# The merge of the branches begins with gate products, with the head means behind them and the variances one branch later

## The chip, the cores and the metric

One core of one Trainium2 chip. The metric is the device time of one execution in microseconds, the median of the runs. The kernel is one launch; the whole computation, two layers, is one instruction program for each engine.

## The reference, cut to what matters

Each layer feeds one input projection to four branches (A: gated convolution, B: neighbourhood attention, C: grouped attention, D: two RWKV passes over chunks of tokens). Branch D is read out with a normalisation over each head of 64 channels, and the four branches are merged by sigmoid gates computed from the layer's input `h`:

```python
def rwkv_readout(ys, bonus, lg, g2, ln_w, ln_b):
    y = ys[0] + ys[1]
    mean = jnp.mean(y, axis=-1, keepdims=True)
    var = jnp.mean(jnp.square(y - mean), axis=-1, keepdims=True)
    y = (y - mean) * lax.rsqrt(var + LN_X_EPS) * ln_w + ln_b
    y = y + bonus[0] + bonus[1]
    return y * (jax.nn.sigmoid(lg) @ g2)

def merge_branches(h, ys, w_branch, w_gate, b_gate, w_o):
    gates = jax.nn.sigmoid(h @ w_gate + b_gate)
    acc = gates[..., :D_MODEL] * (ys[0] @ w_branch[0])
    for i in range(1, N_BRANCH):
        acc = acc + gates[..., i * D_MODEL:(i + 1) * D_MODEL] * (ys[i] @ w_branch[i])
    return acc @ w_o
```

After the merge comes an output projection, a normalisation with a residual, and a gated feed-forward network with its own normalisations. Layer 0 treats 512 tokens (context and latent), layer 1 gives an output for 256 latent tokens only, so that its merge works on tiles half as wide.

## The kernel before, in words

Activations lie transposed: a tile is 128 channels by 512 tokens (256 in layer 1). Each large product is made of three single products, with the weights and the activations split into a high and a low part (`whi`, `wlo`; `project`, L1919 to L1921): one output tile of a gate takes 8 steps of 3, that is 24 products. The high part is cut by ScalarE (L928), the low part by VectorE (L1359), one half block of weights ahead of the products by a fixed distance.

The order of TensorE's work is one list of jobs, `job_list`, the same for every engine: `bank_plan` gives each job one of the eight PSUM banks (a pair of banks to the kinds in `PAIRED`) in the order of the list, and a job may start when the bank's last owner has been emptied. Every engine's program is written out by hand in this order; engines wait for each other by semaphores (`filled` waits for a job's products, `emptied` waits until its bank has been read).

The end of branch D's second pass in a layer is a loop over chunks with the modulation products between its steps (L1966, L1974, and ScalarE's copy L941), then jobs `y1` (L2267) and `y23` (L2279, L2283), which VectorE adds to `YB` (L1769 for `y1`, two instructions for each of two pairs of heads `p`; L1777 for `y23`, one for each). VectorE has three low parts of weights (L1359) to make ahead of these additions.

Then comes the merge:

- `mean`: for each `p`, TensorE multiplies `YB[:, 6 + p]` by a matrix that sums over each head (L2290, waits for `y23` to be added), VectorE subtracts the mean (L1782), ScalarE squares the result (L1264).
- A loop over `J` = 0 to 3 (pairs of output tiles) and in it over branches `i` in `GATE_ORDER` = (2, 0, 1, 3). For branches 2 and 3 TensorE first makes two gate tiles (`gate`, 2 x 24 products), ScalarE takes their sigmoid (L1282). For branches 0 and 1 the gates were computed earlier and come back from memory into `GB` (L869); ScalarE takes their sigmoid in place (L1273). For each branch there are then two tiles of `br`, the branch's own projection (L2309, 4 instructions for each tile), which VectorE multiplies with the gate (L1808) and adds to `ACC` (L1811).
- `READOUT` places the rest of branch D's readout in this loop: at (0, 2), behind the products of branch 2, the sums of squares `var` (L2316) with ScalarE's `roots` (Ln L1255, Exp L1258); at (0, 1) the products `g2` (L2322) with VectorE's `readout` (L1789, L1790, L1792). Branch 3 of `J` = 0 is the first to need the readout.

GpSimd's queue starts the transfers: once `y23` is done, `WB` for the first `J` (the weights of `br`, L864), the saved gates `GB`, the next `WB` after the last has landed, and the residual `X` (L876).

ScalarE has its functions in table sets. `preload_act_table_set(ROOT_TABLE)` loads the set `natural_log_exp_and_others` by name; where a function is not in the set that is loaded, a load (`ACT_TABLE_LOAD`) is put ahead of it. `roots` of before names no set:

```python
def roots():
    for p in range(2):
        s = filled(act, ("var", l, p))
        act.activation(RO[:, 2 + p, c0:c1], s[:, c0:c1], ACT.Ln, ...)
        emptied(act, ("var", l, p))
        act.activation(RO[:, 2 + p, c0:c1], RO[:, 2 + p, c0:c1], ACT.Exp, scale=-0.5)
```

Of the kernel before, what the change touches and what calls it, by code (L numbers as in the profile page):

```python
# [17 lines left out]
ALU = mybir.AluOpType  # L18
ACT = mybir.ActivationFunctionType
# [34 lines left out]

GATE_EARLY, GATE_ORDER = (0, 1), (2, 0, 1, 3)
GATE_TILES = [(2 * J + x, i) for J in range(4) for i in GATE_EARLY for x in range(2)]
READOUT = {(0, 2): "var", (0, 1): "g2"}
SHIFTS = [6, 2, 3, 4, 5, 0, 1]
ACT_Z = [t for t in range(ZT) if t % 2 == 0 or t == Z_NQ + 1]
DVE_Z = [t for t in range(ZT) if t not in ACT_Z]  # L60
# [147 lines left out]
def job_list():  # L208

    jobs = []  # L210
    for l in range(LAYERS):
        jobs += [("ss", l, 0)] + FILL.get(("gap", l, 0), [])
        for q in range(4):
            jobs += FILL.get(("start", l, q), [])
        for n, t in enumerate(Z_ORDER):
            jobs += [("z", l, t)]

            jobs += [(k, l, i) for k, at in (("qss", 5), ("qsw", 14), ("vt", 17)) if n == at for i in range(3)]
        n = len(attention_units(l))
        for i in range(0, n + 2, 2):  # L220
            if i < n:
                jobs += [("S", l, i), ("S", l, i + 1)]
            if i >= 2:
                jobs += [("T", l, i - 2), ("T", l, i - 1)]
            if i // 2 == PREP_STEP[l]["low0"]:
                jobs += [("wl", l, 0, 0), ("al", l, 0, 0), ("kss", l, 0, 0), ("kss", l, 0, 1)]
            if i // 2 == PREP_STEP[l]["low1"]:
                jobs += [("wl", l, 0, 1), ("al", l, 0, 1)]
            jobs += [("gate", l) + t for t in gates_in_step(l, i // 2)]
            jobs += FILL.get(("att", l, i), [])  # L230
            if i >= 2:
                jobs += [("PV", l, i - 2), ("PV", l, i - 1)]
        for d in range(2):
            jobs += [(k, l, d, p) for p in range(2) for k in ("LM1", "ln")]
            jobs += [("bon", l, d, p) for p in range(2)]
            jobs += [("tok", l, d, "v", p) for p in range(2)]
            for n, z in enumerate(LEVELS):
                jobs += [(k, l, d, z, p) for k in ("sx", "tt") for p in range(2)]
                jobs += LEVEL_EXTRA(l, d, n)
                jobs += [("sy", l, d, z, p) for p in range(2)]  # L240
            jobs += [("tt", l, d, 2 * LEVELS[-1], p) for p in range(2)]
            jobs += [(k, l, d, p) for k in ("u0", "at") for p in range(2)]
            for c in range(NCH):
                extra = FILL.get(("chunk", l, d, c), [])
                if c:
                    jobs += [("cu", l, d, c)] + [j for j in extra if j[0] == "mod"]
                if c < NCH - 1:
                    jobs += [("ch", l, d, c)] + [j for j in extra if j[0] == "modt"]
            jobs += [(k, l, d, p) for k in ("y1", "y23") for p in range(2)]
        jobs += [("mean", l, p) for p in range(2)]  # L250
        for J in range(4):
            for i in GATE_ORDER:
                kinds = ("br",) if i in GATE_EARLY else ("gate", "br")
                jobs += [(k, l, j, i) for k in kinds for j in (2 * J, 2 * J + 1)]

                jobs += [(READOUT[J, i], l, p) for p in range(2) if (J, i) in READOUT]
        jobs += [("wo", l, j) for j in range(8)]
        jobs += [("ss", l, 1)] + FILL.get(("gap", l, 1), [])
        jobs += [("ss", l, 2)] + FILL.get(("gap", l, 2), [])
        for j in range(FT):  # L260
            jobs += [("up", l, j, 0), ("up", l, j, 1)]
        jobs += [("down", l, j) for j in range(8)]
        jobs += [("ss", l, 3)] + FILL.get(("end", l, 0), [])
    return {name: g for g, name in enumerate(jobs)}
# [91 lines left out]
def build(nc, a, out):  # L356
    ctx = ExitStack()
    with ctx:
# [70 lines left out]
        def K(name, n=P):  # L429
            return con[:, CON[name]:CON[name] + n]  # L430
# [176 lines left out]
        def filled(eng, name):  # L607

            eng.wait_ge(mm_done, done_at(name))
            return bank(name)  # L610

        def frees(name):

            return bank_free[RELEASE[name][0]]

        def emptied(eng, name):

            eng.wait_ge(frees(name), RELEASE[name][1])
# [273 lines left out]
        def _(act):  # L892
# [106 lines left out]
            for l in range(LAYERS):  # L999
# [250 lines left out]
                        split_until(half_no(("gate", l, 0, GATE_ORDER[0])) + SPLIT)  # L1250

                def roots():
                    for p in range(2):
                        s = filled(act, ("var", l, p))
                        act.activation(RO[:, 2 + p, c0:c1], s[:, c0:c1], ACT.Ln, bias=eps[:, 1:2], scale=1.0 / HD)\  # L1255
                           .then_inc(frees(("var", l, p)), 1)
                        emptied(act, ("var", l, p))
                        act.activation(RO[:, 2 + p, c0:c1], RO[:, 2 + p, c0:c1], ACT.Exp, scale=-0.5)\  # L1258
                           .then_inc(ln_root, 1)


                for p in range(2):
                    emptied(act, ("mean", l, p))
                    act.activation(RO[:, p, c0:c1], YB[:, 6 + p, c0:c1], ACT.Square).then_inc(ln_sq, 1)  # L1264

                for J in range(4):
                    for i in GATE_ORDER:
                        for j in (2 * J, 2 * J + 1):
# [11 lines left out]
                            elif J:  # L1280
                                act.wait_ge(gated, added(l, j - 2, GATE_ORDER[3]))
                            act.activation((rs, rt)[j % 2][:, c0:c1], s[:, c0:c1], ACT.Sigmoid, bias=b)\  # L1282
                               .then_inc(frees(("gate", l, j, i)), 1)
                        if READOUT.get((J, i)) == "var":
                            roots()
                    for j in (2 * J, 2 * J + 1):
# [55 lines left out]
        def _(dve):  # L1342
# [110 lines left out]
            for l in range(LAYERS):  # L1453
# [322 lines left out]
                            v, s = v[:, ::-1, :, :], s[:, :, :, ::-1]  # L1776
                        dve.tensor_tensor(v, v, s, ALU.add).then_inc(frees(("y23", l, d, p)), 1)  # L1777

                for p in range(2):
                    y = YB[:, 6 + p, c0:c1]  # L1780
                    s = filled(dve, ("mean", l, p))
                    dve.scalar_tensor_tensor(y, s[:, c0:c1], -1.0 / HD, y, ALU.mult, ALU.add)\  # L1782
                       .then_inc(frees(("mean", l, p)), 1)

                def readout():
                    for p in range(2):
# [7 lines left out]

                for J in range(4):
                    for i in GATE_ORDER:
                        for j in (2 * J, 2 * J + 1):
                            if i in GATE_EARLY:
                                gt = GB[:, i, j, c0:c1]
# [72 lines left out]
        def _(pe):  # L1872
# [10 lines left out]
            def done(ins):  # L1883
                count[0] += 1
                ins.then_inc(mm_done, 1)
# [127 lines left out]
            for l in range(LAYERS):  # L2013
# [270 lines left out]
                                                 LM1[side(x), h, b, CH:2 * CH], start=False, stop=True)  # L2284
                        done(last)

                for p in range(2):
                    emptied(pe, ("y23", l, 1, p))
                    o = job(("mean", l, p))
                    done(pe.matmul(o[:, c0:c1], K("heads"), YB[:, 6 + p, c0:c1], start=True, stop=True))  # L2290

                pe.wait_ge(ya_ready, 2 * l + 2)
                for i in range(len(units)):
                    if i >= len(units) - NBANK:
# [2 lines left out]
                for J in range(4):  # L2297
                    for i in GATE_ORDER:
                        for j in (2 * J, 2 * J + 1) if i not in GATE_EARLY else ():
                            project(("gate", l, j, i), lambda x, k: HG[:, x, k, c0:c1], c0, c1)  # L2300
                        wb = WB[:, J % 2, :, :]
                        pe.wait_ge(wb_in, 16 * (4 * l + J + 1))
                        if (J, i) == (0, 3):
# [83 lines left out]
```

## Time and profile before

| | |
|---|---|
| median of 3 runs | 1708.73 us (1705.02 to 1710.28) |
| the profiled execution | 1708.98 us, its span 1707.2 us |
| mean granted TensorE clock | 0.973 |
| TensorE products busy | 1616.6 us, 95% of the span |
| VectorE, ScalarE, GpSimd busy | 52%, 46%, 18% |
| layer 0's merge, first block `J` = 0 | from 463.9 us |
| layer 1's merge, first block `J` = 0 | from 1377.8 us |

The profiled execution lies 0.25 us above the median. Times in the views are counted from the start of the span; PE is TensorE, DVE VectorE, ACT ScalarE, POOL GpSimd's engine.

### The profile page before, as it was taken

The page shows a single profiled execution, that of the slowest core. Times are in us where ns is not written, and L with a number is a line of the kernel's source. Part 1 is how long each engine was busy: PE and PEld are TensorE (multiplying, and loading weights), DVE is VectorE, ACT ScalarE, POOL GpSimd, SP SyncE. Part 2 cuts the span into 40 slices and gives each one's busy share as a digit, 9 for nine tenths or more (in the row PEclk, how much of TensorE's full clock was granted, in tenths as well). Part 3 has the DMA queues.
Part 4 walks back from the last instruction along what each step waited for, and adds up shares of the span by engine and source line. Part 5 has one row for each costly group of instructions (what it writes and reads, how often), then busy time and mean ns, then how long its engine had stood idle before and what let it go on. Part 6 is the DMA issues. An engine that isn't in the chain of part 4 may idle for free.

```text
span 1707.2 us, 33042 instructions
## 1 busy us (share of the span) xinstructions
PE 1616.6 (95%) x14136; PEld 1322.9 (77%) x14136; DVE 892.3 (52%) x1438; ACT 781.4 (46%) x1285; POOL 303.8 (18%) x241
## 2 busy tenths in 40 slices
PE   6999999988999998999999998999989879999997
PEld 3788767767666675888888885987877779889997
DVE  3364455564344435555554225655766345667754
ACT  4432556463153235444443224525666454566652
POOL 0150234322010000122222000211452120012201
PEclk9999999999699998999999999999999989999999
DMA  9743334243662232233324434833413375545563
GB/s 337 185 149 99 110 113 131 73 151 102 214 223 82 74 124 99 74 99 99 99 87 79 118 105 149 253 124 111 136 55 126 106 243 173 179 169 172 185 170 115
DMA packets 230496, 234.41 MB, mean 137 GB/s; under 512 B 5904, under 2 KB 217232, under 8 KB 230352
## 3 DMA queue, kind: packets, MB, share of 16 engines
q1 hardware_dynamic: 210720, 190.09, 34.5%
q0 software_dynamic: 15024, 35.92, 7.7%
q10 hardware_dynamic: 4608, 6.29, 1.0%
q8 instruction: 113, 1.85, 0.4%
q14 instruction: 31, 0.25, 0.1%
HBM read 216.55 MB, written 15.73 MB: 136 GB/s over the span
## 4 chain that ended last, share of the span: by engine, by line
PE 70%; DVE 5%; ACT 3%; issue 3%; POOL 0%; DVEq 0%; ACTq 0%
PE ps L1919 16%; PE ps L1920 16%; PE ps L1921 16%; PE ps L2309 5%; PE ps L1966 2%; PE ps L2166 1%; PE ps L2154 1%; PE ps L2206 1%; DVE X L1425 1%; PE ps L1974 1%; PE ps L2128 1%; DVE wlo L1359 1%; PE ps L1942 1%; PE ps L2241 1%; PE ps L1944 1%
## 5 line engine op out<-in xcount | busy, mean ns | idle before, releaser
L928 ACT ACTIVATE whi<-ring 128x1024 fp32r<-128x1024 f32 (+1 forms) x264 | 275.2, 1046 | 539.4 <-PE ps L1921 493.6
L1359 DVE TENSOR_TENSOR wlo<-ring,whi 128x1024 fp32r<-128x1024 f32 (+1 forms) x264 | 326.2, 1240 | 210.8 <-ACT whi L928 210.0
L1919 PE MATMUL ps<-H,whi 128*128 128x512 f32 (+1 forms) x656 | 220.6, 336 | 2.4 <-DVE wlo L1359 2.4
L1921 PE MATMUL ps<-H,wlo 128*128 128x512 f32 (+1 forms) x656 | 220.4, 336 | 0.0
L1920 PE MATMUL ps<-H,whi 128*128 128x512 f32 (+1 forms) x656 | 220.4, 336 | 0.0
L1919 PE MATMUL ps<-HR,whi 128*128 128x512 f32 (+1 forms) x568 | 203.7, 359 | 3.4 <-DVE wlo L1359 3.4
L1921 PE MATMUL ps<-HR,wlo 128*128 128x512 f32 (+1 forms) x568 | 199.7, 352 | 0.0
L1920 PE MATMUL ps<-HR,whi 128*128 128x512 f32 (+1 forms) x568 | 199.6, 351 | 0.0
L1919 PEld LDWEIGHTS ps<-H,whi 128*128 128x128 f32 x656 | 124.5, 190 | 15.7 <-issue 2.9
L1921 PEld LDWEIGHTS ps<-H,wlo 128*128 128x128 f32 x656 | 124.5, 190 | 12.9
L1920 PEld LDWEIGHTS ps<-H,whi 128*128 128x128 f32 x656 | 124.5, 190 | 12.7
L1919 PEld LDWEIGHTS ps<-HR,whi 128*128 128x128 f32 x568 | 108.9, 192 | 20.6 <-issue 7.1
L1920 PEld LDWEIGHTS ps<-HR,whi 128*128 128x128 f32 x568 | 109.0, 192 | 14.2 <-issue 1.0
L1921 PEld LDWEIGHTS ps<-HR,wlo 128*128 128x128 f32 x568 | 108.9, 192 | 14.0
L828 POOL TENSOR_SCALAR pr<-pr,stat 128x512 f32<-128x512 f32 (+1 forms) x48 | 74.6, 1565 | 236.0 <-DVE stat L1631 236.0
L1919 PE MATMUL ps<-UA,whi 128*128 128x512 f32 (+1 forms) x320 | 107.6, 336 | 0.0
L1921 PE MATMUL ps<-UA,wlo 128*128 128x512 f32 (+1 forms) x320 | 107.5, 336 | 0.0
L1920 PE MATMUL ps<-UA,whi 128*128 128x512 f32 (+1 forms) x320 | 107.5, 336 | 0.0
L884 POOL TENSOR_TENSOR CU<-CU,rs 128x512 f32<-128x512 f32 (+1 forms) x22 | 39.5, 1798 | 374.8 <-ACT rs L1327 374.8
L1919 PE MATMUL ps<-HG,whi 128*128 128x512 f32 (+1 forms) x256 | 91.5, 358 | 0.0
L2309 PE MATMUL ps<-YB,WB 128*128 128x512 f32 (+1 forms) x256 | 87.0, 492 | 4.1 <-DVE YB L1792 4.1
L1920 PE MATMUL ps<-HG,whi 128*128 128x512 f32 (+1 forms) x256 | 86.7, 339 | 0.0
(320 smaller groups left out, 3047.2 us busy)
## 6 DMA issues: line engine op xcount, KB each, us to landing
ring<-in_ffn_up SPq DMA_DIRECT2D x44, 1024.0 KB, 5.0
ring<-in_w_gate SPq DMA_DIRECT2D x32, 1024.0 KB, 5.3
ring<-in_ada_w SPq DMA_DIRECT2D x32, 1024.0 KB, 5.2
ring<-in_w_in SPq DMA_DIRECT2D x24, 1024.0 KB, 6.6
ring<-in_ffn_down SPq DMA_DIRECT2D x32, 512.0 KB, 3.7
ada<-in_ada_w SPq DMA_DIRECT2D x8, 1024.0 KB, 11.6
WB<-in_w_branch POOLq DMA_DIRECT2D x8, 1024.0 KB, 8.1
ring<-in_w_o SPq DMA_DIRECT2D x8, 1024.0 KB, 5.0
```

Of the source, the lines that this page charges most:

```text
L828: pool.tensor_scalar(pr[:, u % 4, 0:nk], pr[:, u % 4, 0:nk], stat[:, 2, u % 4:u % 4 + 1], None, ALU.mult).then_inc(p_ready, 1)
L884: pool.tensor_tensor(u, u, (rs, rt)[j % 2][:, c0:c1], ALU.mult).then_inc(u_ready, 1)
L928: act.activation(whi[half_slot(m)][:, 0:kn, :], ring[:, SLOT[raw] % RING, 0:kn, P * half:P * half + P], ACT.Copy).then_inc(hi_done, 1)
L1359: dve.tensor_tensor(wlo[half_slot(m)][:, 0:kn, :], ring[:, SLOT[raw] % RING, 0:kn, P * half:P * half + P], whi[half_slot(m)][:, 0:kn, :].b ...
L1425: ins = dve.scalar_tensor_tensor(x, O[:, i - 1, 256 * s:256 * s + 256], amod[:, k, i - 1, s:s + 1], x, ALU.mult, ALU.add)
L1919: pe.matmul(o[:, c0:c1], hi[:, i, :], part(0, k), start=(k == 0), stop=False)
L1920: pe.matmul(o[:, c0:c1], hi[:, i, :], part(1, k), start=False, stop=False)
L1921: last = pe.matmul(o[:, c0:c1], lo[:, i, :], part(0, k), start=False, stop=(k == kn - 1))
L1942: pe.matmul(o, hi[:, k, :], part(0, k)[:, c0:c1], start=(k == 0), stop=False)
L1944: last = pe.matmul(o, lo[:, k, :], part(0, k)[:, c0:c1], start=False, stop=(k == KT - 1))
L1966: last = pe.matmul(o[STRIP * g:STRIP * g + STRIP, 0:SLOT_N], cpad[:, k, :], w[:, k, :], start=(k < STRIPS), stop=(k >= KT - STRIPS))
L2309: last = pe.matmul(o[:, c0:c1], wb[:, 2 * i + k, P * (j % 2):P * (j % 2) + P], YB[:, 2 * i + k, c0:c1], start=(k == 0), stop=(k == 1))
```

## The change

Three things move, in both layers:

1. TensorE's list begins the merge with the two gate tiles of branch 2; the `mean` jobs stand behind them, ahead of the two `br` tiles of branch 2 (`MEAN_AT` = (0, 2)). VectorE's subtraction and ScalarE's squares follow to the same place: on ScalarE the squares now stand behind the two sigmoids of branch 2.
2. `READOUT` puts `var` and `roots` at (0, 0), behind the products and sigmoids of branch 0, instead of (0, 2).
3. `roots` loads the set `ROOT_TABLE` by name, and takes both Ln first and then both Exp.

The diff, whole but for its context:

```diff
-READOUT = {(0, 2): "var", (0, 1): "g2"}
+READOUT = {(0, 0): "var", (0, 1): "g2"}
+MEAN_AT = (0, 2)
...
-        jobs += [("mean", l, p) for p in range(2)]
         for J in range(4):
             for i in GATE_ORDER:
-                kinds = ("br",) if i in GATE_EARLY else ("gate", "br")
-                jobs += [(k, l, j, i) for k in kinds for j in (2 * J, 2 * J + 1)]
+                if i not in GATE_EARLY:
+                    jobs += [("gate", l, j, i) for j in (2 * J, 2 * J + 1)]
+                if (J, i) == MEAN_AT:
+                    jobs += [("mean", l, p) for p in range(2)]
+                jobs += [("br", l, j, i) for j in (2 * J, 2 * J + 1)]
...
                 def roots():
+                    act.preload_act_table_set(ROOT_TABLE)
                     for p in range(2):
                         s = filled(act, ("var", l, p))
                         act.activation(RO[:, 2 + p, c0:c1], s[:, c0:c1], ACT.Ln, bias=eps[:, 1:2], scale=1.0 / HD)\
                            .then_inc(frees(("var", l, p)), 1)
+                    for p in range(2):
                         emptied(act, ("var", l, p))
                         act.activation(RO[:, 2 + p, c0:c1], RO[:, 2 + p, c0:c1], ACT.Exp, scale=-0.5)\
                            .then_inc(ln_root, 1)
 
-
-                for p in range(2):
-                    emptied(act, ("mean", l, p))
-                    act.activation(RO[:, p, c0:c1], YB[:, 6 + p, c0:c1], ACT.Square).then_inc(ln_sq, 1)
+                def squares():
+                    for p in range(2):
+                        emptied(act, ("mean", l, p))
+                        act.activation(RO[:, p, c0:c1], YB[:, 6 + p, c0:c1], ACT.Square).then_inc(ln_sq, 1)
...
+                        if (J, i) == MEAN_AT:
+                            squares()
                         if READOUT.get((J, i)) == "var":
                             roots()
...
-                for p in range(2):
-                    y = YB[:, 6 + p, c0:c1]
-                    s = filled(dve, ("mean", l, p))
-                    dve.scalar_tensor_tensor(y, s[:, c0:c1], -1.0 / HD, y, ALU.mult, ALU.add)\
-                       .then_inc(frees(("mean", l, p)), 1)
+                def centred():
+                    for p in range(2):
+                        y = YB[:, 6 + p, c0:c1]
+                        s = filled(dve, ("mean", l, p))
+                        dve.scalar_tensor_tensor(y, s[:, c0:c1], -1.0 / HD, y, ALU.mult, ALU.add)\
+                           .then_inc(frees(("mean", l, p)), 1)
...
                 for J in range(4):
                     for i in GATE_ORDER:
+                        if (J, i) == MEAN_AT:
+                            centred()
...
-                for p in range(2):
-                    emptied(pe, ("y23", l, 1, p))
-                    o = job(("mean", l, p))
-                    done(pe.matmul(o[:, c0:c1], K("heads"), YB[:, 6 + p, c0:c1], start=True, stop=True))
-
...
                         for j in (2 * J, 2 * J + 1) if i not in GATE_EARLY else ():
                             project(("gate", l, j, i), lambda x, k: HG[:, x, k, c0:c1], c0, c1)
+                        if (J, i) == MEAN_AT:
+                            for p in range(2):
+                                emptied(pe, ("y23", l, 1, p))
+                                o = job(("mean", l, p))
+                                done(pe.matmul(o[:, c0:c1], K("heads"), YB[:, 6 + p, c0:c1], start=True, stop=True))
```

## Rows read from the trace of the kernel before

**Rows 1.** The page: busy time, share of the span, instructions.

```profile
PE 1616.6 (95%) x14136; PEld 1322.9 (77%) x14136; DVE 892.3 (52%) x1438; ACT 781.4 (46%) x1285; POOL 303.8 (18%) x241
```

**Rows 2.** Waits of TensorE, whole span: us in total, times, longest.

```profile
PE ps L2290 <- DVE YB L1777: 5.4, 2, 3.8
...
PE ps L2309 <- DVE YB L1792: 4.1, 1, 4.1
```

**Rows 3.** Timeline around layer 0's merge start: start, length, instruction, [idle before, releaser].

```profile
460.29 2.80 DVE L1769 TENSOR_TENSOR YB<-YB,ps 64x512 f32<-64x512 f32 x4
...
462.01 0.28 PE L2283 MATMUL ps<-LM,nu 64*64 64x64 f32 x2
...
463.86 1.99 PE L2290 MATMUL ps<-YB,con 128*128 128x512 f32 x4 [1.58 <-DVE YB L1777]
```

**Rows 4.** Timeline around layer 1's merge start.

```profile
1373.68 0.28 PE L2283 MATMUL ps<-LM,nu 64*64 64x64 f32 x4
...
1375.57 1.73 DVE L1769 TENSOR_TENSOR YB<-YB,ps 64x256 f32<-64x256 f32 x4
...
1377.81 2.08 PE L2290 MATMUL ps<-YB,con 128*128 128x256 f32 x4 [3.84 <-DVE YB L1777]
...
1379.32 0.78 PE L1919 MATMUL ps<-HG,whi 128*128 128x256 f32 x1
...
1383.14 0.89 POOL L864 DMA_DIRECT2D WB<-in_w_branch  x1 [6.43 <-DMA WB<-in_w_branch]
```

**Rows 5.** Windows of layer 1: length, PE PEld DVE ACT POOL, granted clock, DMA share, GB/s.

```profile
1375.00:1376.00 1.00, 0.00 (x0) 0.00 (x0) 0.95 (x3) 0.00 (x0) 1.00 (x3) 0.98 0.42 90
...
1382.00:1383.00 1.00, 1.00 (x8) 1.00 (x7) 0.00 (x0) 0.00 (x0) 0.00 (x0) 0.60 1.03 348
...
1403.00:1404.00 1.00, 0.29 (x1) 0.33 (x2) 0.97 (x2) 0.00 (x0) 0.00 (x0) 0.64 0.00 0
...
1406.00:1407.00 1.00, 1.00 (x5) 0.85 (x4) 0.96 (x3) 0.23 (x1) 0.00 (x0) 0.66 0.00 0
```

**Rows 6.** Timeline of TensorE in layer 1, first block of the merge.

```profile
1386.81 1.89 PE L2309 MATMUL ps<-YB,WB 128*128 128x256 f32 x8
...
1393.53 0.47 PE L1919 MATMUL ps<-HG,whi 128*128 128x256 f32 x1
...
1403.70 3.44 PE L2309 MATMUL ps<-YB,WB 128*128 128x256 f32 x8 [4.08 <-DVE YB L1792]
1406.79 0.47 PE L1919 MATMUL ps<-HG,whi 128*128 128x256 f32 x1
```

**Rows 7.** Timeline of ScalarE in the same block.

```profile
1380.38 0.42 ACT L1264 ACTIVATE RO<-YB 128x256 f32<-128x256 f32 x1 [0.44 <-DVE YB L1782]
...
1388.53 1.28 ACT L1255 ACT_TABLE_LOAD   x1
1389.82 0.47 ACT L1255 ACTIVATE RO<-ps,eps 128x256 f32<-128x256 f32 x1
...
1395.13 0.42 ACT L1258 ACTIVATE RO<-RO 128x256 f32<-128x256 f32 x1
```

**Rows 8.** Timeline of VectorE in the same block.

```profile
1397.45 0.42 DVE L1808 TENSOR_TENSOR GB<-GB,ps 128x256 f32<-128x256 f32 x1 [7.50 <-ACT GB L1273]
...
1400.62 0.48 DVE L1789 SCALAR_TENSOR_TENSOR YB<-YB,vec,RO 128x256 f32<-128x256 f32 x1
```

**Rows 9.** ScalarE's groups, whole span: other squares of this kernel.

```profile
L1065 ACT ACTIVATE t<-kk 128x512 f32<-128x512 f32 x8 | 4.5, 615 | 0.0
```

**Rows 10.** One step of the chunk loop, layer 0 then layer 1: timeline and window.

```profile
449.23 0.38 ACT L941 ACTIVATE mrow<-ps 128x256 f32<-128x256 f32 x1 [4.10 <-PE ps L1966]
...
1368.27 0.38 ACT L941 ACTIVATE mrow<-ps 128x256 f32<-128x256 f32 x1 [2.14 <-PE ps L1966]
...
447.00:450.00 3.00, 3.00 (x38) 1.61 (x34) 0.72 (x2) 0.38 (x1) 0.00 (x0) 0.50 0.80 284
...
1364.00:1367.00 3.00, 3.00 (x55) 2.25 (x54) 1.31 (x6) 0.38 (x1) 0.00 (x0) 1.00 1.09 384
```

## The prediction

> **What bounds the kernel now.** The page comes first: TensorE's products are busy for 95% of the span, no other engine for more than 52% [rows 1]. So time can only be won where TensorE waits, runs at its lower clock, or has work taken away. The change takes no product away. I therefore read TensorE's waits over the whole span next and looked for those that the change touches. There are two kinds [rows 2]: 5.4 us in two waits ahead of the mean products (L2290), 3.8 of them in one, and one wait of 4.1 us ahead of a branch product (L2309) that is released by the last instruction of the readout (L1792). All of it lies in the first block of the two merges, so the timelines of these places follow [rows 3, 4, 6], then the windows for the granted clock [rows 5], and ScalarE and VectorE for the chain in front of the readout [rows 7, 8].
>
> The reader should see three things there. In layer 0 TensorE ends the `y23` products at 462.29 and idles to 463.86, while VectorE adds `y1` and `y23` [rows 3]. In layer 1 the same idle stretch is 3.84 us, because VectorE begins these additions only at 1375.57, 1.6 us after TensorE ended at 1373.96 [rows 4]. And layer 1 alone stops once more: the gate products of branch 3 end at 1399.62, and the branch product waits until 1403.70 for the readout [rows 6]; layer 0 has no such wait in the list [rows 2], its gate products being twice as wide.
>
> The granted clock goes with both stops of layer 1 [rows 5]. A window mean of 0.98 says that it fell to its lower level (half, 1.2 of 2.4 GHz) at 1375.96, 2.0 us after TensorE had stopped; 0.60 says that it came back at 1382.8, 5.0 us after TensorE's restart at 1377.81. The second time it fell at 1403.28 (0.64) and came back at 1406.68 (0.66), 3.0 us after the restart at 1403.70.
>
> **Step 1, gate products ahead of the means.** Nothing is removed but the wait. The first gate tile takes over the bank of the first mean job. The eight banks before it belong to `y1` p0, `y1` p1, `y23` p0 and `y23` p1, two each, so both gate tiles need only that VectorE has added `y1` p0; the mean jobs, behind them, then find all four additions long done.
>
> Layer 0: four additions of `y1` take 2.80 us from 460.29, so p0 is done at 461.7, ahead of the end of `y23` at 462.29 [rows 3]. TensorE goes straight on: 463.86 - 462.29 = 1.57 us won. The mean products' own 1.4 us only change place. Bounds: 0 (if another operand of the gate products were as late) and 1.57; I take 1.57, because their activations (`HG`) and weights were there for the products that began 1.4 us later, and nothing in between was waited for.
>
> Layer 1: `y1` p0 is added at 1375.57 + 1.73/2 = 1376.4 [rows 4]. TensorE begins at 1376.5 and still idles for 2.5 of the 3.8 us; I expect the clock to have fallen again at about 1375.96, since at that moment nothing has changed. What is won then depends on when it comes back. The 48 gate products took 7.49 us, 3.48 of them at half clock, so they are 3.48/2 + 4.01 = 5.75 us at full clock; the mean pair took 1.51 us at half, 0.75 at full [rows 4 to 6]. Both together are 6.5 us, and each us at half clock adds half a us. Low for 3.0 to 5.0 us after the restart (the two cases seen): the branch products begin at 1376.5 + 6.5 + 1.5 to 2.5 = 1384.5 to 1385.5, against 1386.81, a gain of 2.3 to 1.3 us. I take 1.8. Bounds: the clock comes back at the old moment, 1382.8: 1386.15, gain 0.7; it never falls: 1383.0, and then the weights `WB`, whose landing at 1383.14 at the latest released GpSimd's next transfer [rows 4], set the start, gain 3.7. The start of that transfer hangs on the end of `y23` alone and is not moved; no other DMA issue on the queues of SP or GpSimd is moved in its order either. What depends on TensorE's progress (the gate weights) comes as much earlier as TensorE does.
>
> **Step 2, the readout's chain.** Let E be the end of the two gate tiles of branch 2 in layer 1. Before, E = 1386.81 and the readout released TensorE at E + 16.9, while the gate products of branch 3 ended at E + 12.8 [rows 6]. Before the first sigmoid of branch 0 ScalarE had five loads of 1.28 us: Ln, Exp, Ln, Exp, Sigmoid the first of them in [rows 7]. Behind it VectorE had eight instructions for branches 0 and 1 (1397.45 to 1400.62, 3.2 us) and then the readout; from its first instruction to TensorE's release 1403.70 - 1400.62 = 3.1 us [rows 6, 8].
>
> After the change, from E: ScalarE ends the second sigmoid at E + 1.7 (before, its next item began at 1388.53 [rows 7]), the two squares at 0.42 each and the two sigmoids of branch 0 at about 0.45 each bring it to E + 3.5, the named load to E + 4.8. TensorE has means 0.75, then 16 branch instructions 3.45 (twice the 1.73 that lie between 1386.81 and the next job, half of 3.44 at half clock), so the first `var` is there at E + 4.6: ScalarE and TensorE come together. Two Ln and two Exp at 0.47 and 0.42 with their gaps are 1.9, the load for Sigmoid 1.3, the first sigmoid of branch 1 0.5: E + 8.5. VectorE then has only the four instructions of branch 1, 1.6, and the readout, 3.1: TensorE is free to go at E + 13.2. It ends branch 3's gate products at E + 0.75 + 12.8 = E + 13.55. So the wait of 4.08 us goes entirely, with 0.3 us to spare, and with it the loss of clock after it: 1403.70 to 1406.68 at half clock, 1.5 us [rows 5, 6]. Together 5.6 us. Bounds: if the chain is longer by x, x - 0.3 comes back as a wait; x is weighed below.
>
> The squares are ready at E + 2.6, `var` asks for them at E + 4.2, so the new place brings no wait there. Banks: `var` takes those of the gate tiles (free with the sigmoids at E + 1.7), branch 3's gate tiles those of branch 0's products, emptied on VectorE by about E + 5. VectorE's low weight parts for `J` = 1 stand behind the readout as before and are done 1.2 us later, at about E + 14.2, before TensorE asks for them at E + 15.3.
>
> In layer 0 the same steps are off the path: the readout was in time before, with the longer gate products as cover, and comes earlier now.
>
> On the loads, trace and page differ. In the trace Ln starts 0.01 us after its load of 1.28 has ended [rows 7]. The Trainium skill, "ScalarE: Activation LUTs", section "What ACT_TABLE_LOAD costs", gives 1283 ns for the load and a drain of about 1380 ns beside it. By that the two loads left in the chain would cost 2.8 us more, the wait would come back with 2.5 us, and the sum would be 6.5 us. The row decides, and I keep 1.28.
>
> **The sum.** 1.57 (layer 0) + 1.8 (layer 1, start) + 4.08 + 1.5 = 8.95, say 9.0 us. Everything behind the merge is a chain in which TensorE is the bound, so I let all of it through. The profiled execution is 1708.98 us, so 1700.0; it lies 0.25 above the median, so 1699.7 for the median.
>
> **The rivals.**
>
> *The clock stays up at layer 1's start.* TensorE's stop is 2.5 us instead of 3.8, the fall came after 2.0. Against it: the fall lies ahead of the new start. For it: layer 1 runs shifted by layer 0's 1.6 us, and the fall may come at another moment. Gain 1.57 + 3.7 + 5.6 = 10.8, 1697.9 us.
>
> *More table loads than I count.* The squares now run behind sigmoids. If Square isn't in the set of Sigmoid, it costs a load and the next sigmoid another: chain longer by 2.6, wait 2.3 us, perhaps with the clock's fall behind it (1.5): 1702.0 to 1703.5 us. The same comes out if the load by name doesn't serve Ln and Exp alike. Against it: the eight squares L1065 sit among Tanh and Exp with no idle time or load of their own [rows 9], and the norms before and behind the merge go through Ln and Exp after one named load. No row has Square behind Sigmoid. The Trainium skill, "ScalarE: Activation LUTs", section "Table sets: the hidden batching unit", says that cheap functions are in every set, and names copy and identity, not the square; by this rule the rival falls if the square counts as cheap.
>
> *Slower: layer 1's chunk loop falls to half clock.* A step of the loop takes 4.10 + 0.38 = 4.48 us in layer 0's second pass at clock 0.50, and 2.14 + 0.38 = 2.52 us in layer 1's at 1.00, for the same products [rows 10]. Nothing in the program differs; only the clock's history does, and the change shifts layer 1 by 1.6 us against it. If the fall comes ahead of this loop, 7 steps x 1.96 = 13.7 us are lost: 1699.7 + 13.7 = 1713.4 us. It decides from 5 steps on (9.8 us, more than the 9.0 won). For it: one of the kernel's loops does it. Against it: the others don't.
>
> *No change to be measured.* The same mechanism in part: two to four steps, or a low stretch in layer 1's attention, costing 4 to 9 us: 1704 to 1709 us. The waits themselves are too plainly TensorE's to vanish without a gain.
>
> **How the numbers follow.** A measurement of this kernel tells from no change what is more than 0.3% (5.1 us). Chances: forecast 0.56; clock stays up 0.10; more loads 0.13; partial loss of clock 0.09; loop at half clock 0.12. The first three are faster by over 0.3% but for a sliver (0.78), the fourth mostly within it (0.10), the last slower (0.12). The range takes the bounds of the first three and the near half of the fourth: low end 1697.9 less 2.7 for the spread of the runs shown, 1695; high end 1703.5 with 3.5 for that spread and lost clock, 1707. Outside lie the slower case and a few hundredths beside it.
>
> **What the profile after would show.** The mean products with no idle time before them in either layer, and layer 1's gate products beginning at 1376.5 less 1.6 = 1374.9. No wait of L2309 on L1792, or one under 0.5 us. In `roots` one load, none at Square, one at the sigmoid of branch 1: six loads fewer in the two layers together. Layer 1's clock at 1.00 through branch 3. Wrong it would be by a low granted clock in layer 1's chunk loops, by a wait of the branch products for `WB`, or by a load at the squares.

## The result

| comparison | before, median (executions) | changed, median (executions) | ratio, 95% interval |
|---|---|---|---|
| first | 1707.02 us (7) | 1691.75 us (7) | 0.9912 (0.9889 to 0.9936) |
| second (`e5_after_again`) | 1706.52 us (29) | 1701.40 us (12) | 0.9966 (0.9942 to 0.9990) |
| third (`e9_after_third`) | 1705.99 us (26) | 1696.43 us (10) | 0.9935 (0.9912 to 0.9958) |

The change makes the kernel faster. The first comparison says by 15.3 us, outside my range; the second says 5.1, the third 9.6. The 29 executions of the changed kernel together have a median of 1697.3 us, some 9 us under the kernel before, whose median stayed between 1706.0 and 1707.0 in every comparison. Why the first number is so far from the others is half of what follows. One execution of the kernel before, in the comparison of `e1` to `e4`, took 3157.85 us; it is a slow one and is left out of every figure here.

First the place that the change touches in layer 1, in the profile after. TensorE, timeline of the merge's first block:

```profile
1366.84 0.55 PE L1929 MATMUL ps<-HG,whi 128*128 128x256 f32 x1 [3.27 <-DVE YB L1776]
...
1376.05 3.62 PE L2319 MATMUL ps<-YB,WB 128*128 128x256 f32 x16
...
1388.71 1.89 PE L2319 MATMUL ps<-YB,WB 128*128 128x256 f32 x8
1390.25 0.47 PE L1929 MATMUL ps<-HG,whi 128*128 128x256 f32 x1
```

The gate products come first, still with a wait, now for the additions of `y1`; the two pairs of branch products behind the means run as one row of 16; and the branch products at 1388.71 have no wait in brackets, where [rows 6] had 4.08 us. From the first branch product to the first gate product of `J` = 1 it is 1390.25 - 1376.05 = 14.2 us, against 1406.79 - 1386.81 = 20.0 before.

ScalarE, then VectorE, in the same block:

```profile
1376.79 0.71 ACT L1269 ACTIVATE RO<-YB 128x256 f32<-128x256 f32 x2
...
1378.32 1.28 ACT L1256 ACT_TABLE_LOAD   x1
1380.14 0.91 ACT L1259 ACTIVATE RO<-ps,eps 128x256 f32<-128x256 f32 x2 [0.54 <-PE ps L2326]
1380.94 0.71 ACT L1263 ACTIVATE RO<-RO 128x256 f32<-128x256 f32 x2
1381.67 1.28 ACT L1278 ACT_TABLE_LOAD   x1
```

```profile
1387.51 0.42 DVE L1800 TENSOR_TENSOR YB<-YB,ps 128x256 f32<-128x256 f32 x1
```

One load ahead of both Ln and both Exp, one behind them, none at the squares (1376.79), each 1.28 us as in [rows 7]. Over the whole trace there are six loads fewer, as forecast: `roots` has 2 where Ln and Exp had 8. The readout ends at 1387.93, 0.8 us ahead of TensorE.

The place that the change doesn't touch is the larger surprise. Layer 0's second chunk loop stands ahead of the first merge, and its instructions are the same in both kernels. In the profile before it ran at clock 0.50 [rows 10] and its last `y23` product ended at 462.3; in the profile after, the loop's step is this, and below it the windows from 413 to 423, 433 to 443, and behind the loop 454 to 458 (columns as in [rows 5]):

```profile
442.59 0.38 ACT L944 ACTIVATE mrow<-ps 128x256 f32<-128x256 f32 x1 [2.14 <-PE ps L1976]
```

```profile
413.00:423.00 10.00, 8.43 (x178) 7.25 (x178) 1.69 (x4) 2.39 (x4) 0.88 (x1) 0.52 0.57 151
...
433.00:443.00 10.00, 10.00 (x178) 7.12 (x176) 4.49 (x16) 1.54 (x4) 0.00 (x0) 1.00 0.99 343
...
454.00:458.00 4.00, 4.00 (x12) 3.09 (x12) 2.18 (x4) 0.00 (x0) 0.63 (x1) 0.57 1.05 368
```

A step takes 2.52 us instead of 4.48, and `y23` ends at 451.9: 10.4 of the 16.6 us between the two spans lie here. The rest, from the two timelines: layer 0's merge start to its `J` = 1 took 1.9 us longer (the clock fell behind the new wait, 0.57 above), layer 1's merge was 6.1 us shorter, other stages 2.0.

### The profile page after: what moved, and what is told of

Read it like the earlier page. It is cut to its first block, busy times and chain, and to the rows that moved or that the text cites. A ratio compares the mean times of both kernels' runs of the same rounds, so it can differ in the third digit from the quotient of the medians.

```text
span 1690.6 us, 33036 instructions
## 1 busy us (share of the span) xinstructions
PE 1601.5 (95%) x14136; PEld 1312.3 (78%) x14136; DVE 894.9 (53%) x1438; ACT 773.6 (46%) x1279; POOL 302.9 (18%) x241
## 3 DMA queue, kind: packets, MB, share of 16 engines
q8 instruction: 113, 1.85, 0.4%
## 4 chain that ended last, share of the span: by engine, by line
PE 70%; DVE 5%; issue 3%; ACT 2%; DMA 0%; POOL 0%; ACTq 0%; DVEq 0%; POOLq 0%
PE ps L1929 17%; PE ps L1930 17%; PE ps L1931 17%; PE ps L2319 5%; PE ps L2176 1%; PE ps L2164 1%; PE ps L1976 1%; PE ps L2216 1%; DVE X L1432 1%; DVE wlo L1366 1%; PE ps L1952 1%; PE ps L2138 1%; PE ps L1953 1%; PE ps L2127 1%; PE ps L1954 1%
## 5 line engine op out<-in xcount | busy, mean ns | idle before, releaser
L1930 PEld LDWEIGHTS ps<-HR,whi 128*128 128x128 f32 x568 | 108.3, 191 | 14.2 <-issue 1.0
L1931 PE MATMUL ps<-HG,wlo 128*128 128x512 f32 (+1 forms) x256 | 87.7, 343 | 0.0
```

The source lines that it names most:

```text
L1930: pe.matmul(o[:, c0:c1], hi[:, i, :], part(1, k), start=False, stop=False)
L1931: last = pe.matmul(o[:, c0:c1], lo[:, i, :], part(0, k), start=False, stop=(k == kn - 1))
```

## The experiments

Three measures from each trace, beside the times: **start**, from the end of the last `y23` product to the first branch product (gate products and means, in either order), in each layer, and **chain**, from layer 1's first branch product to the first gate product of `J` = 1. All in us, from one trace each; "third half" is VectorE's third low part, put behind its additions:

```
kernel                   layer 0 loop, clock   start 0  start 1  chain
before                   half to its end        14.3     12.8    20.0
e1 before again          half in part           16.8     13.2    20.1
e3 roots only            full                   18.3     12.5    14.2
e4 no mean move          full                   19.0     13.5    14.2
e7 filler in wait        half to its end        14.9     13.3    18.4
e12 before, third half   half in part           13.9     10.8    20.1
e2 mean only             full                   14.5     10.9    19.9
after                    full                   16.2     12.5    14.2
e5 after again           full                   15.0     10.8    14.2
e9 after, third          half in part           14.7     10.9    14.2
e11 var at (0, 2)        half to its end        13.0      8.5    14.2
e6 third half later      half to its end        12.9      9.2    14.3
e10 the same again       full                   13.0      8.7    14.3
e8 input later           half in part           18.1      9.7    14.3
```

**The kernel before again.** No edit.

> The kernel before, unchanged, once more. The comparison of the two traces left 10.4 of 16.6 us ahead of anything that the change touches: in layer 0's second pass, whose chunk loop ran at half clock before (last y23 product ends at 462.3) and at full clock after (451.9). Theory A (the clock's history decides in each execution anew, whatever the kernel): this trace may show either, and the median lies within 3 us of the kernel before. Theory B (the low clock in that loop belongs to this kernel): y23 ends at 462 again. In both, layer 1's stretch from the last y23 product to the first gate product of J = 1 is 32.8 us, give or take 1.7 for the clock.

Measured: 1706.91 us, ratio 1.0005 (0.9982 to 1.0028), and a trace with another draw. Windows of layer 0's loop:

```profile
432.00:442.00 10.00, 10.00 (x106) 6.69 (x104) 2.24 (x8) 1.15 (x3) 0.00 (x0) 0.50 0.64 211
442.00:452.00 10.00, 10.00 (x203) 7.71 (x201) 4.88 (x16) 3.11 (x5) 0.00 (x0) 0.99 0.99 333
```

Half clock in the first part of the loop, full in the second; `y23` ends at 456.0, neither of the two values expected, but theory A stands: the same kernel gave another clock in this loop. Layer 1's stretch from `y23` to `J` = 1 is 13.2 + 20.1 = 33.3 us, as expected, and the three waits of the merges are there as before:

```profile
458.41 3.04 PE L2290 MATMUL ps<-YB,con 128*128 128x512 f32 x4 [2.37 <-DVE YB L1777]
...
1372.80 2.08 PE L2290 MATMUL ps<-YB,con 128*128 128x256 f32 x4 [4.41 <-DVE YB L1777]
...
1398.50 2.04 PE L2309 MATMUL ps<-YB,WB 128*128 128x256 f32 x4 [4.07 <-DVE YB L1792]
```

**Step 1 alone.** The changed kernel with the old `READOUT` and the old `roots`.

```diff
-READOUT = {(0, 0): "var", (0, 1): "g2"}
+READOUT = {(0, 2): "var", (0, 1): "g2"}
...
-                    act.preload_act_table_set(ROOT_TABLE)
...
-                    for p in range(2):
                         emptied(act, ("var", l, p))
```

> Only step 1: gate products ahead of the means; var and roots stay at (0, 2) in their old form. Theory of the merge: TensorE's idle stretch at layer 1's start falls from 3.8 to some 3.3 us, the wait for the readout stays at 4.1 us with the clock's fall behind it, and the stretch from y23 to J = 1 is 31 to 32 us against 32.8; about 2 us faster in all by the merge. Rival: the start is where the time is won, so this alone gives 28 us or less. Layer 0's y23 end tells on the clock: 452 or 462.

Measured: 1703.85 us, ratio 0.9977 (0.9952 to 1.0002), not told from no change by itself. In the trace TensorE waits 2.75 us at layer 1's start and still 3.86 us for the readout; the chain is 19.9 and the stretch 30.8 us, a little under the 31 to 32 expected and far from the rival's 28. The theory holds, the rival falls.

**Step 3 alone.** The kernel before with the new `roots`.

```diff
                 def roots():
+                    act.preload_act_table_set(ROOT_TABLE)
                     for p in range(2):
...
+                    for p in range(2):
                         emptied(act, ("var", l, p))
```

> Only step 3: roots with the named load and both Ln first; means at the start, var at (0, 2) as before. Three loads of 1.28 us less in the chain of the readout take 3.9 us from the wait of 4.1 us, and the clock has no time to fall behind it: the stretch from y23 to J = 1 is 27 to 28 us against 32.8, 5 us faster in all by the merge. Rival (Sigmoid's and the other branches' work bounds the chain, not the loads): 31 us or more. Layer 0's y23 end tells on the clock: 452 or 462.

Measured: 1697.99 us, ratio 0.9958 (0.9936 to 0.9981). ScalarE in layer 1:

```profile
1383.73 1.28 ACT L1253 ACT_TABLE_LOAD   x1
1385.02 0.84 ACT L1256 ACTIVATE RO<-ps,eps 128x256 f32<-128x256 f32 x2
1385.75 0.72 ACT L1260 ACTIVATE RO<-RO 128x256 f32<-128x256 f32 x2
1386.49 1.28 ACT L1275 ACT_TABLE_LOAD   x1
1387.78 1.71 ACT L1275 ACTIVATE GB<-GB,vec 128x256 f32<-128x256 f32 x4
```

The first sigmoid of branch 0 stands 1387.78 - 1383.73 = 4.05 us behind the start of the first load, against 8.3 before (1388.53 [rows 7] to 1396.86). The wait for the readout is gone, the chain is 14.2 us: this step alone takes all of the 5.8 us. The median is 8.7 us under that of the kernel before, more than the 5 expected, and by the ratio's interval 3 to 11 us.

**Steps 2 and 3 without step 1.** The last kernel, and `READOUT` as in the change.

> Steps 2 and 3 without step 1: roots as in the changed kernel and var at (0, 0), the means at the start. No wait for the readout; the stretch from y23 to J = 1 is 27 to 28 us, the same as with the roots alone within 0.5 us, so that the place of var is worth nothing beside them. Rival (the place of var is what takes the wait away): over 1 us shorter than with the roots alone. Layer 0's y23 end tells on the clock: 452 or 462.

Measured: 1700.75 us, ratio 0.9958 (0.9933 to 0.9982); chain 14.2, the same. TensorE waits 3.72 us ahead of the means in layer 0 and 4.04 in layer 1. Beside the new `roots` the place of `var` is worth nothing; with the old `roots` it was not run.

**The changed kernel again.** No edit.

> The changed kernel, unchanged, once more. Known by now: the time of one execution goes with its mean granted clock, which differs from one execution to the next in stages that the change doesn't touch. Theory A (the change is worth what its merges show: some 6 us in layer 1, 3 to 4 in layer 0): the median lies 9 to 11 us under the kernel before, so 1696 to 1698 us beside 1707, and the 15 us of the first comparison had some luck of the clock in it. Theory B (the changed kernel has a higher clock elsewhere too, in most executions): 14 to 16 us under it again, with a mean clock of 0.980 against 0.975.

Measured: 1701.40 us, 5.1 under the kernel before, with a mean clock of 0.974 against 0.975. Theory B falls: the first comparison's clock of 0.980 was not the kernel's own. The 9 to 11 us of theory A weren't met either, so a third comparison had to settle the size; it stands below.

**VectorE's third low part behind the additions.** The changed kernel with

```diff
                     if d == 1:
-                        split_until(half_no(("gate", l, 0, GATE_ORDER[0])) + SPLIT)
+                        split_until(half_no(("gate", l, 0, GATE_ORDER[0])) + SPLIT - 1)
...
+                split_until(half_no(("gate", l, 0, GATE_ORDER[0])) + SPLIT)
+
                 def centred():
```

> The changed kernel, and VectorE makes the third low part of weights, the one whose weights land last, behind the additions of y1 and y23 instead of ahead of them. Theory (TensorE's rest wait at the merge's start, 3.3 us in layer 1 and 1.9 in layer 0, is VectorE's third low part, which waits for a transfer): the wait falls to 1 us or less in both layers, and with it the clock's fall in layer 1; the stretch from y23 to J = 1 falls from 26.7 to 23 to 25 us in layer 1; 2 to 5 us faster than the changed kernel. Rival (the additions or the bank set the start): no change of more than 0.5 us in that stretch.

Measured: 1697.52 us, ratio 0.9936 (0.9911 to 0.9960), beside 0.9966 for the changed kernel in the same comparison. TensorE's wait is 1.57 us in layer 1, a little over what was expected, and in layer 0 under 0.2; in layer 1 the clock doesn't fall. What is late next is `WB`: 0.81 us ahead of the first branch product.

**Filler in the wait.** The kernel before, with products that keep TensorE busy:

```diff
+                        first_br = None
                         if (J, i) == (0, 3):
+                            if l:
+                                first_br = job(("br", l, 0, 3))
+                                for k in range(9):
+                                    pe.matmul(first_br[:, c0:c1], wb[:, 0, 0:P], YB[:, 0, c0:c1],
+                                              start=(k == 0), stop=(k == 8))
                             for p in range(2):
                                 emptied(pe, ("g2", l, p))
...
-                            o = job(("br", l, j, i))
+                            o = first_br if first_br is not None and j == 0 else job(("br", l, j, i))
```

> The kernel before, with nine extra products (3.9 us) on layer 1's last wait, ahead of the wait for the readout; they write the bank that the next product overwrites. This measures the clock's fall behind the wait by itself. Theory (the wait of 4.1 us costs 1.5 us more because the clock falls): with the filler the clock stays at 1.00 there, the branch products behind it take 1.7 us instead of 3.1, and the stretch from y23 to J = 1 falls from 32.8 or 33.3 to 31.3 to 31.9 us. Rival (the clock falls all the same, or the filler delays the readout): 32.8 us or more.

Timeline of TensorE and the window of the same stretch:

```profile
1401.81 4.05 PE L2308 MATMUL ps<-YB,WB 128*128 128x256 f32 x18
1405.93 1.97 PE L2315 MATMUL ps<-YB,WB 128*128 128x256 f32 x8
1407.55 0.47 PE L1919 MATMUL ps<-HG,whi 128*128 128x256 f32 x1
```

```profile
1402.00:1407.50 5.50, 5.43 (x25) 4.48 (x25) 5.11 (x11) 1.52 (x3) 0.00 (x0) 1.00 0.06 20
```

The row of 18 is the nine extra products, and the branch products follow it 1405.93 - 1389.15 = 16.8 us behind the first branch product, where the readout freed TensorE after 16.9 us before: the filler doesn't delay them. The clock stays at 1.00, the branch products take 1.6 us instead of 3.1 [rows 6], the chain is 18.4 instead of 20.0: the clock's fall behind this wait costs 1.6 us, by itself. The time of the whole kernel doesn't tell so little (1707.60 us, ratio 1.0006, 0.9988 to 1.0025).

**The saved input later.** The changed kernel with one more wait on GpSimd's queue:

```diff
                 pool.wait_ge(h_saved[l], 32)
+                pool.wait_ge(mm_done, done_at(("cu", l, 1, 1)))
                 for part in range(2):
                     pool.dma_start(HG[...
```

> The changed kernel, and GpSimd starts the transfers that bring back the saved input (HG, 4 MB in layer 0) only at the second step of the chunk loop, some 20 us later. In every execution TensorE stands still for 2.7 to 4.0 us at about 411 to 417 in layer 0, released by nothing in the profile, while these transfers hold the DMA engines at over 0.9, and the clock falls right behind it. Theory (its own instructions are being fetched behind these transfers): the stop is gone, or moved into the chunk loop where a step then takes longer, and layer 0's low stretch at 413 to 424 is gone; 3 to 6 us faster if nothing takes its place. Rival (the stop belongs to that place of the program, whatever the transfers do): it stays at 2.7 us or more and the time is the same; if the transfers land after the last y23 product, the merge's start waits for them and it is slower.

The stop in the profile after (timeline), and what is left of it here; then, of this kernel, the window around it and a line of TensorE's waits:

```profile
414.57 0.90 PE L2127 MATMUL ps<-con,t 128*128 128x128 f32 x3 [4.04 <-issue]
```

```profile
419.11 0.31 PE L2177 MATMUL ps<-TN,LM 64*64 64x32 f32 x6 [0.92 <-issue]
```

```profile
408.00:419.00 11.00, 9.92 (x371) 8.99 (x368) 2.96 (x7) 6.67 (x12) 0.00 (x0) 1.00 0.02 4
```

```profile
PE ps L1977 <- DMA ring<-in_ada_w: 8.9, 4, 3.7
```

The stop and the low clock behind it are gone, so the stop belongs to the transfers of `HG`. That TensorE waits for its instructions there is inferred: no engine was waited for, and the profile's label is "issue". The DMA records bear it out. One queue (q8) is called "instruction" and brings packets of 16 KB. In the profile after, one of them runs from 412.15 to 413.20, 8.9 us behind the start of the packet before, and TensorE goes on at 414.57. In all 13 traces with a stop such a packet starts 7.3 to 9.0 us behind the one before, and TensorE goes on 1.2 to 1.6 us after it has landed; in `e8` the packets at this place start 3.9 to 4.2 us apart. Which engine's instructions they hold isn't shown.

But 8.9 us of waits for the modulation weights (6.2 in layer 0's loop, 2.7 in layer 1's) take its place, and the clock falls in layer 0's loop instead: 1705.66 us, ratio 0.9996 (0.9981 to 1.0011). The gain of the change is used up.

**The third comparison, with the version and two halves.**

> The changed kernel for the third time, to settle its size: 15 us under the kernel before in the first comparison, 5.8 in the second (ratio 0.9966). Theory A (the merges are worth 9 to 11 us, and the rest is the draw of the clock in stages that the change doesn't touch): the ratio lies at 0.993 to 0.996, 7 to 12 us. Theory B (the first comparison was right): 0.991 or under. Theory C (the second was): 0.997 or over.

Measured: ratio 0.9935, 9.6 us between the medians, theory A.

> The changed kernel with VectorE's third low part behind the additions, again, since the first run of it had few executions. It is 3 to 5 us faster than the changed kernel beside it; in its trace TensorE's wait ahead of the first gate product is under 0.5 us in layer 0 and about 1.6 in layer 1, and layer 1's stretch from y23 to J = 1 is 23 to 25 us.

The edit is that of the third low part above. Measured: 1693.09 us, ratio 0.9917 (0.9886 to 0.9948), 3.3 us under the changed kernel beside it; VectorE around layer 1's start, TensorE's first gate products in both layers, and the windows over layer 1's start:

```profile
1365.53 2.36 DVE L1366 TENSOR_TENSOR wlo<-ring,whi 128x1024 fp32r<-128x1024 f32 x2
1367.91 1.74 DVE L1776 TENSOR_TENSOR YB<-YB,ps 64x256 f32<-64x256 f32 x4
1369.68 0.75 DVE L1784 TENSOR_TENSOR YB<-YB,ps 128x256 f32<-128x256 f32 x2
1370.35 1.22 DVE L1366 TENSOR_TENSOR wlo<-ring,whi 128x1024 fp32r<-128x1024 f32 x1
```

```profile
454.49 0.47 PE L1931 MATMUL ps<-HG,whi 128*128 128x512 f32 x1 [0.32 <-DVE YB L1776]
...
1369.02 0.35 PE L1931 MATMUL ps<-HG,whi 128*128 128x256 f32 x1 [1.55 <-DVE YB L1776]
```

```profile
1366.00:1369.00 3.00, 1.16 (x59) 1.03 (x60) 2.92 (x5) 1.06 (x1) 1.12 (x2) 1.00 0.44 149
1369.00:1372.00 3.00, 2.98 (x25) 3.00 (x26) 2.52 (x5) 0.00 (x0) 1.21 (x2) 1.00 0.97 285
```

Two low parts, the additions, then the third. Both waits are as expected, and the clock holds at 1.00 over the start. In both comparisons this is the fastest kernel, by 3.3 and 3.9 us between medians; the intervals of its ratio and of the changed kernel's overlap, so the size is open. As in `e6`, the branch products in layer 1 now wait for `WB`, 0.33 us.

**Step 2 undone.** The changed kernel with `READOUT = {(0, 2): "var", (0, 1): "g2"}`.

> The changed kernel with step 2 undone: var and the roots at (0, 2), behind branch 2, the rest as changed. By the chain worked out, the readout then frees TensorE at E + 13.9 against its arrival at E + 13.55: a wait of 0.4 us in layer 1 and none in layer 0, so a stretch from y23 to J = 1 within 0.7 us of the changed kernel's, and no difference in time that can be told. Rival (the place of var carries a good part of the gain): a wait of over 1.5 us, and the clock's fall behind it.

Measured: 1695.12 us, ratio 0.9930 (0.9901 to 0.9958), beside 0.9935. Chain 14.2, no wait for the readout over 0.3 us: the place of `var` is worth nothing beside the new `roots`, as without step 1.

**The kernel before with the third low part behind the additions.** The same edit on the kernel before.

> The kernel before with nothing changed but VectorE's third low part, put behind the additions of y1 and y23. Theory (VectorE is what is late at the merge's start): the wait ahead of the means falls from 3.8 to 4.4 us to about 2.5 in layer 1, and in layer 0 from some 3.8 to 1.5; the wait for the readout stays at 4.1 us with the clock's fall. 2 to 4 us faster than the kernel before. Rival: the means wait as long as before.

Measured: 1703.74 us, ratio 0.9982 (0.9955 to 1.0009); wait ahead of the means in layer 1 2.47 us instead of 3.8 to 4.4, start 10.8 instead of 13.1, and in layer 0 no wait at all; the wait of 4.08 for the readout is there. It was VectorE, with the third half ahead of its additions, that was late. The 2 to 4 us expected in time aren't told from no change: the median is 2.3 us lower.

## Why the prediction was right or wrong

**The readout's chain (5.6 us forecast)** was right. The chain fell from 20.0 to 14.2 us, 5.8. It was 4.1 of wait and 1.6 of clock (filler), where I had 4.08 and 1.5. But I had worked with steps 2 and 3 as one chain: the loads alone do it (`e3`), and the place of `var` adds nothing to them (`e4`, `e11`). TensorE's reserve was 0.8 us and not 0.3. The rival of more table loads falls: there was none at the squares, and ScalarE pays 1.28 us for a load and no more: in `e3` Ln starts at 1385.02, the load having ended at 1385.01. The drain that the Trainium skill, "ScalarE: Activation LUTs", section "What ACT_TABLE_LOAD costs", adds to each load isn't in these traces.

**Layer 1's start (1.8 us)** was right within the clock's draw. The five traces with the old order and the old place of the third half have starts of 12.5 to 13.5 us, mean 13.1; the five of the new order (`e2`, after, `e5`, `e9`, `e11`) 8.5 to 12.5, mean 10.7: 2.4 us. The wait was 1.8 to 3.3 us where I had 2.5, longer when VectorE's third half came late. In `e11`, where it was 1.8, the rival's case came: the 48 gate products ran at clock 1.00 in 5.8 us, and the start of 8.5 us is the shortest of the five; in the profile after the clock was at half for them until 1372.5.

**Layer 0's start (1.57 us)** is a term that was mis-sized. It is 1.6 where the loop ahead of it ran at half clock to its end (before and `e7`, mean 14.6, against `e11` 13.0). Where the loop ran faster TensorE reaches the end of `y23` earlier, and VectorE, with three low parts to make and in all of these traces but `e1` a wait of 0.4 to 1.3 us ahead of the third, whose weights land late, doesn't: the old order then takes 16.8 to 19.0, mean 18.0 (`e1`, `e3`, `e4`), the new one 14.5 to 16.2, mean 15.1 (`e2`, after, `e5`, `e9`), a gain of 2.9 us. That VectorE has added `y1` p0 before TensorE ends `y23`, as the sum has it, was true of the execution that I read, with its slow loop; in the profile after its additions begin at 452.1, behind the end of `y23` at 451.9, and the gate products wait 1.85 us. With 2.9, 2.4 and 5.8 the merges are worth 11.1 us in such an execution.

**The range** failed, and the step is "2.7 for the spread of the runs shown". One execution differs from the next by more: 1699.7 to 1718.7 us among those of the kernel before in the third comparison alone, and 1689.5 to 1710.3 us among the 29 of the changed kernel. I had read in [rows 10] that the same loop runs at either clock and priced it as a rival in one direction, a loss for layer 1; the profile of before was itself in the unfavourable draw, and an execution can win those 10 us as well.

How the clock and the kernel come apart: over 101 executions of the kernel before whose mean clock is on record (those beside `e1` to `e4`, beside `e5` to `e8` and beside `e9` to `e12`, and `e1` itself), time and clock have a correlation of -0.91. A line fitted to these and the 29 of the changed kernel, with one slope and two levels, has 1.13 us for each 0.001 of mean clock, and at equal clock the changed kernel is 7.0 us faster (standard error 0.4). Its mean clock is 0.9768 against 0.9745, which is 2.7 us more. A part of that is the change's own: the 3.4 us at half clock around the wait for the readout (1403.28 to 1406.68 in the profile before) are 0.0010 of a mean clock, some 1.1 us by this slope, which is an estimate. The rest, 1.6 us, is the draw or the starts of the merges; the runs don't tell which. The seven executions of the first comparison had a mean clock of 0.9797, the twelve of the second 0.974: by that slope 3 us too fast and 3 us too slow for the 0.9768 of all 29. At equal clock the three sets of executions agree within 2 us (1698.6, 1700.6 and 1699.5 us at 0.975).

The comparisons ran on more than one chip, but the kernel before had nearly the same median and mean clock in the second and the third (1706.5 and 1706.0 us, 0.9749 and 0.9746), so nothing points to the chip for their difference; that of the first comparison isn't on record.

So the forecast of 9.0 us is close to what the three comparisons come to together (9.2 us between the medians), and the range was too narrow for a median of seven. The closeness is in part luck: at equal clock, with the change's own part of the clock, it is 7.0 + 1.1 = 8.1 us, while the stretches in the traces add up to 9.8 (1.6 + 2.4 + 5.8) to 11.1 us; where the difference goes wasn't found. Why the clock falls in that loop in one execution and not in the next stays open. A stop of 2.7 to 4.3 us that ends between 413.8 and 417.7 is in every trace but that of `e8`, with a low stretch behind it; what then decides was not found.

## What to carry to other kernels

Where ScalarE stands in a chain, count its table loads first: grouping two Ln and two Exp behind one named load took the whole wait for the readout here, and moving the `var` jobs as well took nothing more. Ahead of a switch between stages, look at what the engine that must hand over does last, and put work that waits for a transfer behind the hand-over; here that cut the waits in `e6`, `e10` and `e12`, but the gain in time, 2 to 4 us by the medians, isn't sure in any of them. Read a mean clock with every time: if it differs between executions, compare stretches between fixed events of the trace, or times at equal clock, before a median of a few.

## What the runs showed of the hardware that I had not expected

The same instructions took 2.52 or 4.48 us a step from one execution to the next, by the granted clock alone, which stayed at half for up to 30 us while TensorE was busy throughout (window 433 to 463 of `e11`: busy 30.00 of 30.00 us, clock 0.50). And transfers of data, 4 MB at a DMA share near 1, stopped TensorE for 2.7 to 4.3 us at a point where it waited for no other engine, and it went on 1.2 to 1.6 us after a packet of the queue of instructions had landed. Started some 20 us later they didn't stop it there, but it then waited 8.9 us for weights.
